# Scores of two heads issued together on the two halves of TensorE's rows

### What does this kernel compute?

```python
u = rms_norm(h, norm_pre[layer]);  proj = u @ w_in[layer]
y_d = diff_branch(...)     # two softmax maps per head, QK dim 32
y_b = dilated_branch(...)  # 4 heads, dim 64: s = q.k * dim**-0.5 + bias, softmax, p @ v
y_c = sparse_branch(...)   # 4 heads, dim 64: the same over the top 128 keys of a token indexer
y_a = mla_branch(...)      # latent attention, QK dim 96
y = jnp.concatenate([y_a, y_b, y_c, y_d], axis=-1) @ w_out[layer]   # each branch times SiLU(gate)
h = h + rms_norm(y, norm_post[layer])
```

### What was edited?

Jobs 4 and 5, 6 and 7, 8 and 9, 10 and 11 become pairs. For a pair, a score step makes the same row block of both heads: the three products of the one head are issued alternately with those of the other, the one on rows 0-63, the other on rows 64-127, into two banks. The row blocks of a pair come in the order 128, 512, 256, 384 columns. Both heads are normalised and turned behind the pair's last score step, while the next pair is scored. The function that made the list of steps is replaced by the list itself, in which the steps of jobs 4 to 11 and some rounds of the top-k search stand at other places; the number of products, tiles and rounds is the same. VectorE waits for each half of a pair on a semaphore of its own.

```diff
+PAIRS = [jobs[0] for jobs in PV_JOBS if JOBS[jobs[0]][0] in "BC"]
+PAIR_Q = (0, 3, 1, 2)
...
+SCHEDULE = """
+    unit cq 0, unit cq 1, unit qi 0, unit qi 1, unit dq 0, idx 0, unit dq 1, idx 1, unit dv 0, idx 2, unit dv 1, idx 3
+    unit dv 2, idx 4, unit dv 3, idx 5, unit dk 0, idx 6, idx 7, topk 4, unit dk 1, topk 3, unit gd 0
+    scores 0 0 2, topk 2, unit gd 1, scores 0 2 5, unit gb 0, scores 0 5 7, topk 1, scores 0 7 8
+    scores 1 0 2, norm 0, unit gb 1, topk 1, scores 1 2 5, turn 0 0, turn 0 1, topk 1, unit ckv 0, topk 1
+    scores 1 5 7, topk 1, turn 0 2, turn 0 3, scores 1 7 8, topk 1
+    scores 2 0 2, norm 1, unit bq 0, scores 2 2 5, turn 1 0, turn 1 1, topk 2, unit bq 1
+    scores 2 5 7, pv 0, topk 1, turn 1 2, turn 1 3, scores 2 7 8
+    scores 3 0 2, norm 2, topk 3, unit bk 0, turn 2 0, turn 2 1, scores 3 2 5, topk 2, unit bk 1
+    scores 3 5 7, pv 1, turn 2 2, turn 2 3, scores 3 7 8, dsquares 0
+    scores 4 0 2, norm 3, dscale 0, topk 1, unit cqq 0, turn 3 0, turn 3 1, scores 4 2 4, dnorm 0, pv 2, topk 2
+    turn 3 2, turn 3 3, topk 2
+    scores 4 4 6, topk 1, unit cqq 1, topk 2, unit ck 0, topk 1, scores 4 6 8, topk 3, unit ck 1, topk 1, pv 3
+    dsquares 1, topk 2
+    norm 4, scores 6 0 2, dscale 1, topk 2, unit bv 0, turn 4 0, turn 4 1, topk 1, unit bv 1, norm 5, topk 1, unit bv 2
+    turn 4 2, turn 4 3, topk 1, scores 6 2 4, dnorm 1, topk 4, unit bv 3, turn 5 0, turn 5 1, topk 1, unit gc 0
+    scores 6 4 6, turn 5 2, turn 5 3, fill 8, fill 9, unit gc 1, pv 4, scores 6 6 8
+    norm 6, scores 8 0 2, norm 7, turn 6 0, turn 6 1, unit ga 0, turn 6 2, turn 6 3, scores 8 2 4
+    turn 7 0, turn 7 1, fill 10, squares_a
+    scores 8 4 6, turn 7 2, turn 7 3, fill 11, unit ga 1, pv 5, scores 8 6 8, mix 6, aup_head
+    norm 8, scores 10 0 2, norm 9, turn 8 0, turn 8 1, aup 0, turn 8 2, turn 8 3, aup 1, scores 10 2 4
+    aturn 0, turn 9 0, turn 9 1
+    scores 10 4 6, turn 9 2, turn 9 3, aup 2, aturn 1, aup 3, pv 6, scores 10 6 8, aturn 2, aturn 3, mix 7
+    norm 10, scores 12 0 2, norm 11, scores 12 2 4, turn 10 0, turn 10 1, turn 10 2, turn 10 3, turn 11 0, turn 11 1
+    turn 11 2, turn 11 3
+    scores 13 0 2, norm 12, scores 13 2 4, pv 7, mix 3, mix 2, turn 12 0, turn 12 1, turn 12 2, turn 12 3
+    scores 14 0 2, norm 13, scores 14 2 4, mix 4, turn 13 0, turn 13 1, turn 13 2, turn 13 3
+    scores 15 0 2, norm 14, scores 15 2 4, pv 8, mix 5, turn 14 0, turn 14 1, turn 14 2, turn 14 3
+    norm 15, ya 0, turn 15 0, turn 15 1, ya 2, turn 15 2, turn 15 3, ya 1, pv 9, mix 0, mix 1
+"""
...
+def score_tiles(step):
+
+    _, j, a, b = step
+    if j in PAIRS:
+        return [(i, j + i % 2, 0, PAIR_Q[i // 2]) for i in range(a, b)]
+    return [(i, j, *divmod(i, NB)) for i in range(a, b)]
+
+
+def scored(j):
+
+    if JOBS[j][0] in "BC":
+        return S_AT[j - j % 2] + 2 * NB - 1 + j % 2
+    return S_AT[j + 1]
...
+        def wait_scores(eng, l, j, i):
+
+            if j in PAIRS:
+                eng.wait_ge(pair_ready[i % 2], (l * len(PAIRS) + PAIRS.index(j)) * NB + i // 2 + 1)
+            else:
+                eng.wait_ge(scores_ready, l * ONE_AT[NJ] + ONE_AT[j] + i + 1)
...
-                dve.wait_ge(exp_done, l * NSJ + S_AT[j + 1])
+                dve.wait_ge(exp_done, jobs_scored(l, j))
...
+                    if br in "CB":
+                        qk = cqk if br == "C" else bqk
+                        for i in range(step[2], step[3], 2):
+                            q = PAIR_Q[i // 2]
+                            qs, ks = slice(q * P, (q + 1) * P), slice(0, WID[q])
+                            b = [score_bank(l, NS_IDX + S_AT[j] + i + half)[:, 0:WID[q]] for half in range(2)]
+                            for t, (pq, pk) in enumerate(((0, 0), (0, 1), (1, 0))):
+                                for half in range(2):
+                                    rows = slice(HD * half, HD * half + HD)
+                                    ins = nc.tensor.matmul(b[half], qk[rows, 0, pq, h // 2, qs], qk[rows, 1, pk, h // 2, ks],
+                                                           start=t == 0, stop=t == 2)
+                                    if t == 2:
+                                        ins.then_inc(pair_ready[half], 1)
+                        continue
                     for i in range(step[2], step[3]):
                         m, q = divmod(i, NB)
                         b = score_bank(l, NS_IDX + S_AT[j] + i)[:, 0:WID[q]]
@@ -1301,14 +1284,9 @@
                             pair = 2 * (h % 2) + m
                             ins = nc.tensor.matmul(b, st[0:96, 0, pair, qs], st[0:96, 1, pair, ks],
                                                    start=True, stop=True)
-                        elif br == "A":
+                        else:
                             ins = nc.tensor.matmul(b, aqk[0:A_QK, 0, h, qs], aqk[0:A_QK, 1, h, ks],
                                                    start=True, stop=True)
-                        else:
-                            qk = cqk if br == "C" else bqk
-                            rows = slice(HD * (h % 2), HD * (h % 2) + HD)
-                            ins = three(b, qk[rows, 0, 0, h // 2, qs], qk[rows, 0, 1, h // 2, qs],
-                                        qk[rows, 1, 0, h // 2, ks], qk[rows, 1, 1, h // 2, ks], True, True)
                         ins.then_inc(scores_ready, 1)
```

More of the change, by code:

```diff
@@ L105 @@
 ]
[L108 to L117, removed]
-def layer_steps():
[L132 to L196, removed]
-        else:
[L198 to L208, removed]
@@ L209, in layer_steps @@
+"""
+def layer_steps():
+    st = list(HEAD_UNITS)
+    rounds = 0
+    for words in SCHEDULE.replace("\n", ",").split(","):
+        words = words.split()
+        if not words:
+            continue
+        step = tuple(int(w) if w.isdigit() else w for w in words)
+        if step[0] == "topk":
+            step = ("topk", rounds, rounds + step[1])
+            rounds = step[2]
+        st.append(step)
+    assert rounds == TOPK_ROUNDS
     return st
@@ L296 @@
 NS = NS_IDX + NSJ
+ONE_AT = [NS_IDX + NB * sum(n for n, (b, _) in zip(MAPS[:j], JOBS) if b in "DA") for j in range(NJ + 1)]
+def score_tiles(step):
[7 more added lines that the diff above has]
+    return S_AT[j + 1]
 STACKED = [("qi", 0), ("qi", 1), ("dq", 0), ("dq", 1), ("dk", 0), ("dk", 1)]
@@ L500, in trunk @@
         scores_ready, relu_done, index_added = sem("scores_ready"), sem("relu_done"), sem("index_added")
+        pair_ready = [sem(f"pair_ready{i}") for i in range(2)]
         select_done, bias_ready = sem("select_done"), sem("bias_ready")
@@ L531, in jobs_scored @@
         def jobs_scored(l, j):
-            return l * NSJ + S_AT[j + 1]
+            return l * NSJ + scored(j)
+        def wait_scores(eng, l, j, i):
[3 more added lines that the diff above has]
+                eng.wait_ge(scores_ready, l * ONE_AT[NJ] + ONE_AT[j] + i + 1)
         def wait_gated(eng, l, k):
@@ L618, in _ @@
                     if c == 1 and name != "qi":
-                        sp.wait_ge(scores_ready, l * NS + NS_IDX // (2 if name == "dq" else 1))
+                        sp.wait_ge(scores_ready, l * ONE_AT[NJ] + NS_IDX // (2 if name == "dq" else 1))
                     sp.wait_ge(parts_stored[s % 2], 16 * (3 * l + s // 2 + 1))
@@ L795, in _ @@
                     if name in ("bq", "bk"):
-                        act.wait_ge(scores_ready, l * NS + NS_IDX + S_AT[2])
+                        act.wait_ge(scores_ready, l * ONE_AT[NJ] + ONE_AT[2])
                     if name in ("cqq", "ck"):
-                        act.wait_ge(scores_ready, l * NS + NS_IDX + S_AT[4])
+                        act.wait_ge(scores_ready, l * ONE_AT[NJ] + ONE_AT[4])
                     act.wait_ge(unit_ready, n + 1)
@@ L828, in _ @@
                         n = l * NS + step[1] * 3 + SEL_BLOCKS.index(q)
-                        act.wait_ge(scores_ready, n + 1)
+                        act.wait_ge(scores_ready, l * ONE_AT[NJ] + step[1] * 3 + SEL_BLOCKS.index(q) + 1)
                         if relus[0] >= 4:
@@ L835, in _ @@
                 if kind == "scores":
[L836 to L839, removed]
+                    for i, j, m, q in score_tiles(step):
+                        act.wait_ge(shifted, l * NSJ + S_AT[step[1]] + i + 1)
                         pr = probs[probs_buffers(j)[m]][:, POFF[q]:POFF[q] + WID[q]]
@@ L1058, in _ @@
                 if kind == "scores":
[L1059 to L1070, removed]
+                    for i, j, m, q in score_tiles(step):
+                        br, h = JOBS[j]
+                        if br != "A":
+                            dve.wait_ge(strips_loaded[h], 16 * (3 * l + BRANCHES.index(br) + 1))
+                        if br == "C":
+                            dve.wait_ge(bias_ready, l * HEADS + h + 1)
+                        elif last_user(j) is not None:
+                            dve.wait_ge(turn_ready, NB * (l * NJ + last_user(j) + 1))
```

(2 more changed lines are left out.)

### What did one profiled run look like?

One profiled execution on the slowest core, in us unless ns is written; L12 is line 12 of the kernel. 1 busy time (PEld: TensorE's weight loads), 2 busy tenths in 40 slices (PEclk: granted clock), 3 DMA queues, 4 the chain that ended last, 5 costly groups with the idle time before them and its releaser, 6 DMA issues. The chain is left out here.

```text
span 729.2 us, 10470 instructions
## 1 busy us (share of the span) xinstructions
PE 673.7 (92%) x3836; PEld 544.3 (75%) x3836; DVE 431.8 (59%) x1067; ACT 329.5 (45%) x750; POOL 241.4 (33%) x208
## 2 busy tenths in 40 slices
PE   3996999999999999889998999999999999988996
PEld 2885977887897764458997897778788876445896
DVE  4311597889788654561272148888978975456114
ACT  4422444565333645661434345366533364567121
POOL 1352343253236632000525344425323563200030
PEclk9998999999999978999999999999999998899999
DMA  9467874423222210303362486742322221030202
GB/s 267 104 218 230 261 201 130 146 73 103 73 73 73 73 58 1 116 0 116 89 178 84 137 261 212 199 135 83 102 73 73 73 74 58 0 116 1 83 25 97
DMA packets 66754, 81.48 MB, mean 112 GB/s; under 512 B 10720, under 2 KB 52320, under 8 KB 66703
## 3 DMA queue, kind: packets, MB, share of 16 engines
q1 hardware_dynamic: 66703, 80.81, 36.0%
HBM read 70.28 MB, written 13.93 MB: 115 GB/s over the span
## 5 line engine op out<-in xcount | busy, mean ns | idle before, releaser
L697 POOL TENSOR_TENSOR w_low<-w_raw,w_high 128x512 fp32r<-128x512 f32 (+2 forms) x156 | 198.7, 1305 | 396.3 <-ACT w_high L737 396.3
L1219 PE MATMUL bank<-uT,w_high 128*128 128x512 f32 x400 | 160.8, 402 | 0.0
L1221 PE MATMUL bank<-uT,w_low 128*128 128x512 f32 x400 | 159.2, 398 | 0.0
L1220 PE MATMUL bank<-uT,w_high 128*128 128x512 f32 x400 | 158.7, 397 | 0.0
L841 ACT ACTIVATE probs<-probs,negmax 128x128 f32<-128x128 f32 (+3 forms) x160 | 89.0, 557 | 92.4 <-DVE negmax L1074 92.1
L1219 PEld LDWEIGHTS bank<-uT,w_high 128*128 128x128 f32 x400 | 76.1, 190 | 18.4 <-issue 1.0
L1221 PEld LDWEIGHTS bank<-uT,w_low 128*128 128x128 f32 x400 | 75.7, 189 | 17.9
L1220 PEld LDWEIGHTS bank<-uT,w_high 128*128 128x128 f32 x400 | 76.2, 190 | 16.5
L737 ACT ACTIVATE w_high<-w_raw 128x2048 fp32r<-128x2048 f32 (+2 forms) x40 | 74.7, 1867 | 29.5 <-DMA w_raw<-in_w_out 24.1
L1219 PE MATMUL bank<-w_high,mix 128*128 128x256 f32 x256 | 72.4, 283 | 1.0 <-DVE mix L1159 1.0
L1221 PE MATMUL bank<-w_high,mix 128*128 128x256 f32 x256 | 71.6, 280 | 0.0
(11 more groups left out here) (145 smaller groups left out, 1079.7 us busy)
## 6 DMA issues: line engine op xcount, KB each, us to landing
w_raw<-in_w_in SPq DMA_DIRECT2D x28, 1024.0 KB, 5.4
w_raw<-in_w_out SPq DMA_DIRECT2D x8, 1024.0 KB, 5.0
parts_dram<-staging SPq DMA_DIRECT2D x12, 512.0 KB, 6.0
strips<-strips_dram SPq DMA_DIRECT2D x24, 256.0 KB, 4.6
dqk<-parts_dram SPq DMA_DIRECT2D x24, 256.0 KB, 4.3
hX<-in_x SPq DMA_DIRECT2D x8, 512.0 KB, 6.3
strips_dram<-table_dram SPq DMA_DIRECT2D x1, 3328.0 KB
qidx<-parts_dram SPq DMA_DIRECT2D x12, 256.0 KB, 4.2
```

The lines of the kernel that those rows point to most:

```text
L697: ins = nc.gpsimd.tensor_tensor(w_low[:, s, ks, 0:w], w_raw[:, s, ks, 0:w], w_high[:, s, ks, 0:w].bitcast(F32), ALU.subtract)
L1219: nc.tensor.matmul(out_ap, lh, rh, start=start, stop=False)
L1220: nc.tensor.matmul(out_ap, lh, rl, start=False, stop=False)
L1221: return nc.tensor.matmul(out_ap, ll, rh, start=False, stop=stop)
```

### How long did it take before?

| | before |
|---|---|
| time, median of 2 runs | 730.04 us (728.61 to 731.47) |
| the profiled execution: time, span | 731.04 us, 729.2 us |
| mean granted TensorE clock | 0.972 |
| TensorE busy | 673.7 us, 92% |
| TensorE weight loads (overlap the products) | 544.3 us, 75% |
| VectorE busy | 431.8 us, 59% |
| ScalarE busy | 329.5 us, 45% |
| GpSimd busy | 241.4 us, 33% |

### Did it help?

The kernel now needs 4.4% more time.

The changed kernel takes 763.42 us (median, 761.53 to 768.97) against 731.32 us before: 1.0437 times the time, with a 95% interval of 1.041 to 1.0464. It is slower by 32 us, 19 us above the upper end of the forecast range. The profiled execution took 760.83 us, its span is 759.0 us and its mean granted clock 0.951.

A forecast was written before the change was run, and what follows sets the result against it. The prediction took TensorE, 92% busy over the span, to bound the kernel where the change acts. From 730.0 us it took 8.4 for overlap and added 7 for remaining waits: 729 us, 80% between 715 and 744.

The forecast's parts named there:

- Overlapped products save 8.4 us: Score products of head pairs on TensorE: couples gain at 512 and 384 columns only, 1.05 us per pair, 8.4 us in all.
- Two waits of 3.3 us per layer, before the turns of jobs 6 and 8: TensorE has only 0.66 us of work before these turns, so waits about 3.3 us twice per layer, 13 us in all.
- Job 6's chain: From last scores to turn: shift to exponential 0.60 us, exponential with sum about 0.8, normalising 2.55, together 4.0 us.
- About half of the waits comes back in the A heads, so 7 us stay: VectorE and ScalarE get ahead during waits; A heads, where TensorE idles, give back about half of 13 us; 7 stay.
- The low clock as the way to the slow side, 745 us: Rival: full waits add low-clock stretches; per layer 6 us unrecovered, 5 lost, about 745 us; slower by over 2%: 0.12.

### Why was the prediction wrong?

The changed kernel took 763.4 us where 729 us was forecast. **The main cause is that TensorE waits for VectorE's normalising before the first turns of three pairs in each layer: 22.7 us against 2.1 before, with more time at the low clock behind these waits.** Moving three entries of the list of steps, with the joint products kept, brought the kernel from 763.4 to 739.9 us, 24 of the 32 us. Of the rest, 6.6 us went when, besides, the last pair was scored sooner and its turns were no longer all in one row (733.3 us, 1.003 times the time before, interval 0.9997 to 1.0063; 5 us by the kernel before as measured beside each). Scoring two heads at once is not slow in itself; the list that came with it is.

Point by point:

- *Overlapped products save 8.4 us.* Right in kind, too small. The prediction let every couple pay for two weight loads of 0.11 us and so saw nothing to win at 128 and 256 columns. But the loads of the two halves overlap as well. After the change six products take 0.55 us at 128 columns, 0.62 at 256, 0.79 at 384 and 0.97 at 512, 2.93 us together. Before, a head took 0.95 us for its two narrow blocks and 1.49 us for its two wide ones, so two heads took 4.88 us. That is 1.95 us per pair and 15.6 us in all.
- *Two waits of 3.3 us per layer, before the turns of jobs 6 and 8.* The size came out (3.7 us each), the count did not, and the reason held for job 6 alone, so that the size at job 8 is luck. A third wait, 3.4 us before the turns of job 4, was missed: there lie two units of 24 products in between, and the prediction looked at TensorE's work only. VectorE walks through the same list in order, and between the last scores of job 4 and its normalising the list has a unit, a product with V, the squares of D and six rounds of the top-k search, so it began to normalise 10 us after the last shift (206.8 against 196.6 us). Job 8 waited for the same reason, behind the start of branch A, not for its own chain. With these two normalisings alone moved ahead, these two waits went (22.7 to 9.2 us in both layers) and the kernel took 749.8 us. Job 6's chain was as the prediction told it; its normalising took 3.37 us where 2.55 was set.
- *About half of the waits comes back in the A heads, so 7 us stay.* This is the step that failed most. The prediction had no row for what ends the idle time in the A heads, and nothing came back: in the first layer TensorE idles 12.5 us from branch A's preparation to the output, where it had idled 8.3. About half of the earlier idle time (4.4 us) is turns that wait for ScalarE's copy of an earlier turn, which a delay before the stage does not shorten. The change put the eight turns of jobs 10 and 11 in a row behind A's first scores, and with these moved forward the stage idles 8.0 us. The waits for copies grew in all from 8.9 to 17.2 us; most of that growth, 2.9 us in the first layer, stands before turns of jobs 7 and 9, ahead of the A heads' own turns, where the prediction had no wait at all.
- *The low clock as the way to the slow side, 745 us.* In the sum itself it stood at nothing; only this rival had it. The mechanism came. In the first layer the clock fell to 1.2 GHz at 207.3 and 241.5 us, each time after TensorE had stood idle for some 2 us, and it stayed there into the units behind. The stretches at 1.2 GHz grew from 42.9 to 75.9 us, worth about 11 us by an estimate from TensorE's busy time in them (35.9 and 57.8 us). That busy time fell as the waits were taken out: to 52.4 us with two normalisings moved, and to 44.3 with a unit moved ahead of job 6's turns as well. With products that nothing uses in the waits the clock stayed up at those two places and the time fell by 8 us, but new low stretches came later and TensorE was busy at the low clock for 60.3 us, so no run measures the clock's share by itself. The stretch around the third wait (268.8 to 282.4 us) is not new: the kernel before has one as long, from 265.1 to 278.8 us.

The sum as it should have stood, for the profiled executions: 33.4 us more idle time of TensorE, plus 10.9 us for the clock, less 15.6 us for the overlap, makes 28.7; the spans differ by 29.8. The forecast had 13 us of waits with 6 of them given back, nothing for the clock, and 8.4 us for the overlap. Measured, the waits for normalising grew by 20.6 us, and in place of the 6 us given back 12.8 us of further idle time came.

What stays open: the version with the three entries and the last pair moved (733.3 us) is level with the kernel before although its score products take 15.5 us less. Its idle time is 7.5 us longer than before the change (63.0 against 55.5), mostly turns of the pairs that wait for ScalarE's copies (15.5 us of such waits against 8.9), which no run removed. TensorE is also busy 7.9 us longer at the low clock (43.8 against 35.9), worth about 4 us. Its span is only 0.9 us shorter (728.3 against 729.2), so some 3 us are not accounted for.

### What carries over to other kernels?

When engines walk through one list in order, read a dependency's distance on each engine's own queue: the time between a producer's input and its turn in its list counts, not the work that the consumer has in between. A change that makes two items finish together needs the consumer's filler moved with it; check each first use behind the pair. Do not count idle time later in the program as room that absorbs a delay until you know what ends that idle time: here about half of it was ScalarE's copies, and the change made these waits longer.

### What did the runs show of the hardware?

- Products on rows 0-63 and 64-127 overlap without being issued alternately. With three products of the one half issued, then three of the other, six at 512 columns took 0.97 us, the same as alternating, and the semaphore of the first half's third product belongs to the fifth of the six to start (221.309 us), so products of the other half had overtaken it, if the order of issue was still that of the program when it reached the engine, which the trace does not show. The Trainium skill, "TensorE: Matmul & The Clock Gate", Part 3 (its opening and The mechanism), says that products on different row groups run at once, which agrees, and that products keep program order in start and end, which this run, read so, does not bear out; the measurement decides.
- Normalising a head took VectorE 3.37 us while GpSimd was splitting weights (busy 4.00 of 4 us from 238 to 242), and 1.27 us for the next head, just after. In both kernels every head of B, C and A that was normalised with GpSimd idle took 1.27 to 1.28 us. A head that took 2.55 us in the kernel before (from 251.43 us) had GpSimd at work beside it for 1.67 us of them. That GpSimd's work is the cause was not tested.
- The score banks did not become the bottleneck. The Trainium skill, "TensorEngine Tiling (Array Packing)", PSUM Bottleneck, warns that copying out of PSUM may become the bottleneck once packed tiles have made TensorE four times as fast. Here, with two tiles, the products' waits for the shifts that empty the banks rose from 2.6 to 7.1 us (2.7 + 2.6 + 1.8), a small part of the loss, and only 1.8 of them stand before the pairs' own products.
